# GpSimd's two-input instructions of the product-key stage, cut into 4 and 12 pieces

## The chip, the cores and the metric

The kernel runs on one core of a Trainium2 chip. Five engines take part: TensorE (PE: matrix products; PEld is its weight loading), VectorE (DVE), ScalarE (ACT), GpSimd (POOL) and SyncE (SP, which here only issues transfers). The metric is the device time of one execution in microseconds; the number that counts is the median of several runs.

## The reference, cut to what matters

Two transformer-like blocks are computed one after the other for 512 tokens of width 1024. The change touches only the last layer, the product-key ("PEER") layer. With `hn` the normed tokens, it is:

```python
idx, gate = ...                  # per token 8 heads x 16 of 16384 experts, and a softmax weight for each
u = expert_down[ib]              # one row of 1024 per chosen expert
act = gelu(einsum('bld,blhkd->blhk', hb, u))
coef = gb * act                  # gb: the gates
vv = expert_up[ib]
out = einsum('blhk,blhkd->bld', coef, vv)
h = h + out
```

## The kernel before, in words

The layer is not computed by gathering rows, except for 128 of the 512 tokens. For the other `DTOK` = 384 tokens ("dense") the whole table of 16384 experts goes through TensorE in 64 blocks of 256 experts, and the gates are spread to a dense array, zero where an expert was not chosen. So there are two passes of 64 blocks, counted by one index `q` from 0 to 127:

- The down pass (`q` under `PAIRS` = 64): the scores of 256 experts for 384 tokens, then Gelu by ACT, stored to DRAM as `a`. Beside it DVE chooses the experts of all tokens (`Selection`, lines 3427 and 3431 are its two-input steps), TensorE and ACT spread the gates, and they are stored to DRAM as `g`.
- The up pass (block `b = q - PAIRS`): `a` is loaded back, multiplied with the gates, and the product weighs the rows of the up table: 36 matmuls a block that add up in PSUM over all 64 blocks.

Beside both passes the 128 remaining tokens go the other way: GpSimd issues an indirect transfer per chosen expert (line 3629, 128 for each table), and DVE takes a row at a time: `dot` tasks (line 3835) in the down pass, `acc` tasks (line 3846) in the up pass.

TensorE works with a float32 number as two parts, a rounded high part (`fp32r`) and the low part that is left. So each table block of 2 x 1024 columns in `raw` (a ring of 3) is cast to `high` by ACT (line 3732, two halves) and subtracted to `low` by `low_half` (line 3535, two halves). Who makes which half: GpSimd both halves of the first blocks (`q < early`), then the second half of each block up to `q` = 63; DVE the rest, in the up pass all. A semaphore counts finished halves.

In the up pass one block goes through this chain, each arrow a wait:

- SP loads `a` of block b into one of two tiles (line 3605), once DVE has finished the low part `c_low` of block b-2. Every fourth block a load of gates (line 3596) stands ahead of it.
- GpSimd multiplies the tile of 128 x 768 with the gates in place (line 3644): `product`. After it, and only after it, GpSimd issues the row transfers due at this block. Its loop is one block ahead: at index `q` it forms the product of block `q - 63`.
- ACT casts the product to `c_high` (line 3791), in its order behind the two casts of the table block.
- DVE subtracts to `c_low` (line 3802). Its order in a block is written out: two low halves, then `c_low`, then the `acc` rows of the block.
- TensorE starts the block when `high`, `low`, `c_high` and `c_low` are there (lines 3704 to 3707). ACT casts the table block after next when TensorE is done with a block, since `high` and `low` are two deep.

An earlier part of the kernel already cuts its GpSimd subtractions: `Feed.pool` (line 731) makes four instructions of 32, 256 or 512 columns, by `LOW_PARTS = 4`, the constant that the change uses too.

Of the kernel before, what the change touches and what calls it, by code (L numbers as in the profile page):

```python
# [15 lines left out]
ALU = mybir.AluOpType  # L16
ACT = mybir.ActivationFunctionType
F32 = mybir.dt.float32
# [6 lines left out]
D = 1024  # L25
# [453 lines left out]
LOW_PARTS = 4  # L479
# [2782 lines left out]
DTOK = DENSE * P  # L3262
PAIRS = PEER_KEYS // 2
PEER_BLOCKS = 2 * PAIRS
PR_RAW = 3
G_TOK = 4
G_GROUPS = DTOK // G_TOK
G_BATCH = 16
# [193 lines left out]
def peer_experts(nc, io, hn, hnT, h, ident, found, late, table, a_dram, g_dram, h_dram, out):  # L3462
# [18 lines left out]
    with Stage(nc, "peer") as st:  # L3481
        raw, raw_in = table.raw, table.raw_in
        high = st.sb("high", [P, 2, 2 * D], F32R)
        low = st.sb("low", [P, 2, 2 * D], F32R)
# [13 lines left out]
        g_tile = spread[:, 0:6 * D].rearrange("p (s n k t) -> p s n k t", s=2, n=G_BATCHES, k=G_KEYS)  # L3498
        a_tile = spread[:, 6 * D:6 * D + 4 * DTOK].rearrange("p (s j t) -> p s j t", s=2, j=2)
# [7 lines left out]
        low_done_pool = st.sem("low_done_pool")  # L3507
        high_done, low_done, scored, summed, gelu_done = (
            st.sem(x) for x in ("high_done", "low_done", "scored", "summed", "gelu_done"))
# [4 lines left out]
        product_done, c_high_done, c_low_done, tile_summed, added, stored = (  # L3514
            st.sem(x) for x in ("product_done", "c_high_done", "c_low_done", "tile_summed", "added", "stored"))
# [15 lines left out]
        def low_half(engine, q, half):  # L3531

            cols = slice(half * D, (half + 1) * D)
            engine.wait_ge(high_done, 2 * q + half + 1)
            return engine.tensor_tensor(low[:, q % 2, cols], raw[:, q % PR_RAW, cols],  # L3535
                                        high[:, q % 2, cols].bitcast(F32), ALU.subtract)

        def low_made(engine, q, half):

            if half == 0 and q < PAIRS and q >= early:  # L3540
                engine.wait_ge(low_done, q - early + 1)
            elif q < PAIRS:
                engine.wait_ge(low_done_pool, 2 * q + half + 1 if q < early else early + q + 1)
            else:
                engine.wait_ge(low_done, PAIRS - early + 2 * (q - PAIRS) + half + 1)

        def lows_made(engine, q):
            if q < PAIRS:
                low_made(engine, q, 0)
            low_made(engine, q, 1)  # L3550
# [8 lines left out]
        with nc.Block() as block:  # L3559
# [55 lines left out]
            @block.gpsimd  # L3615
            def _(pool):
                def gather(n):
                    table, which = (io["peer_down_2"][0], 0) if n < PEER_SLOTS else (
                        io["peer_up_t"].rearrange("k p d -> (k p) d"), 1)
                    slot = n % PEER_SLOTS  # L3620
                    if n == 0:
                        pool.wait_ge(select.selected, 1)
                        pool.tensor_copy(row_idx[:, :, :], select.row_f[:, :, :]).then_inc(idx_done, 1)
                        pool.wait_ge(idx_done, 1)
                    if n >= ROW_RING:
                        pool.wait_ge(row_used, n - ROW_RING + 1)
                    elif n == DENSE + 1:
                        pool.wait_ge(h_out, 16)
                    pool.indirect_dma_start(  # L3629
                        rows[n % ROW_RING], None, table,  # L3630
                        bass.IndirectOffsetOnAxis(ap=row_idx[:, which, slot:slot + 1], axis=0)
                    ).then_inc(row_in[n % ROW_RING], 16)

                done = 0
                for q in range(PEER_BLOCKS):
                    for half in (0, 1) if q < early else (1,) if q < PAIRS else ():
                        low_half(pool, q, half).then_inc(low_done_pool, 1)
                    b = q - PAIRS + 1
                    if 0 <= b < PAIRS:
                        g = 2 * b // G_KEYS  # L3640
                        pool.wait_ge(a_in[b % 2], 16 * (b // 2 + 1))
                        pool.wait_ge(g_in[g % 2], 16 * (g // 2 + 1))
                        first = 2 * b - g * G_KEYS
                        pool.tensor_tensor(  # L3644
                            a_tile[:, b % 2, :, :].rearrange("p j (n t) -> p j n t", t=G_BATCH),
                            a_tile[:, b % 2, :, :].rearrange("p j (n t) -> p j n t", t=G_BATCH),
                            g_tile[:, g % 2, :, first:first + 2, :].rearrange("p n j t -> p j n t"),
                            ALU.mult).then_inc(product_done, 1)
                    while done < n_rows and (row_at[done - ROW_RING] + 1 if done >= ROW_RING else
                                             rows_chosen + 2) <= q:  # L3650
                        gather(done)
                        done += 1

            @block.tensor
            def _(pe):
# [19 lines left out]
                for q in range(PAIRS):  # L3675
                    tasks = [t for t in plan[q] if t[0] == "g" or (t[0] == "finish" and t[1] >= 1)]
                    d_high, d_low = (buf[:, q % 2, :].rearrange("p (j k c) -> p j k c", j=2, k=KD)
                                     for buf in (high, low))
                    for j in range(2):
                        tile = 2 * q + j  # L3680
                        pe.wait_ge(high_done, tile + 1)
                        if tile >= 4:
                            pe.wait_ge(gelu_done, tile - 3)
                        out_t = ps[:, tile % 4, 0:DTOK]
                        for k in range(KD):
                            pe.matmul(out_t, d_high[:, j, k, :], hn_high[:, k, 0:DTOK], start=(k == 0), stop=False)  # L3686
                            pe.matmul(out_t, d_high[:, j, k, :], hn_low[:, k, 0:DTOK], start=False, stop=False)  # L3687
                            if k % 2 and tasks and not (j == 0 and k == 1):
                                kind, i, *n = tasks.pop(0)
                                if kind == "finish":  # L3690
                                    turn(i - 1)
                                else:
                                    spread_group(group_no[("g", i, n[0])])
                        low_made(pe, q, j)
                        for k in range(KD):
                            last = pe.matmul(out_t, d_low[:, j, k, :], hn_high[:, k, 0:DTOK], start=False,  # L3696
                                             stop=(k == KD - 1))
                        last.then_inc(scored, 1)
                    assert not tasks
# [260 lines left out]
def second_block(nc, io, x, h_dram, ident, out, dbg=None):  # L3960
# [10 lines left out]
    with Stage(nc, "b2") as st:  # L3971
# [265 lines left out]
        with Stage(nc, "peerbuf") as s1:  # L4237
            hn = s1.sb("hn", [P, NT, D])
            hnT = split_of(s1, "hnT", [P, KD, SEQ])
            found = (s1.sb("found", [P, NT, 2 * PEER_HEADS, PEER_TOP]),  # L4240
                     s1.sb("found_at", [P, NT, 2 * PEER_HEADS, PEER_TOP], U32))
            late = s1.sb("late", [P, NT, LATE, PEER_KEYS])
            table = TableRing(io, s1)
            query_scores(nc, io, x, hn, hnT, ident, *found, late, table)
            peer_experts(nc, io, hn, hnT, x, ident, found, late, table, a_dram, g_dram, hd_dram, out)
# [113 lines left out]
```

## Time and profile before

| | us |
|---|---|
| median of 3 runs | 4220.21 |
| lowest, highest | 4218.74, 4221.72 |
| the profiled execution, its own time | 4209.08 |
| its span in the trace | 4207.3 |
| PE busy in the span | 3960.0 (94%) |
| DVE busy | 2969.1 (71%) |
| POOL busy | 1265.1 (30%), 810 instructions |

The span is what the trace covers; 1.8 us of the profiled execution lie around it. Times in the rows below are microseconds from the start of the span. An engine's time "busy" counts an instruction from its start to its end, and an instruction that is held up after its start counts as busy too. A row "x4" of the timeline merges four instructions that follow each other; its duration is that of all four.

### The profile page before, as it was taken

What the parts mean: (1) busy time and instruction counts of PE and PEld (TensorE: products, weight loads), DVE (VectorE), ACT (ScalarE), POOL (GpSimd) and SP (SyncE); (2) the same over time, 40 slices, a digit from 0 to 9 for tenths busy, and PEclk for the clock granted to TensorE, in tenths of its full rate; (3) what the DMA queues carried; (4) which work ended last, traced back from release to release, by engine and by line L of the source; (5) the groups of instructions that cost most, each with busy time, mean ns of one, the idle gap of its engine ahead of it and who ended that gap; (6) DMA issues with size and microseconds to landing.
All of it is one profiled execution on the core that took longest, in us unless ns stands there. A gap on an engine that the chain in (4) does not pass through costs nothing. (4 is left out here: it accounts for less than half of the span.)

```text
span 4207.3 us, 57881 instructions
## 1 busy us (share of the span) xinstructions
PE 3960.0 (94%) x21653; PEld 3137.9 (75%) x21653; DVE 2969.1 (71%) x3695; ACT 2282.9 (54%) x2941; POOL 1265.1 (30%) x810
## 2 busy tenths in 40 slices
PE   8999699999999999999699789898989999999999
PEld 7888466666666666666579777777889999988887
DVE  4365588888888888888445442443899777788885
ACT  4443367776777767767344335332349998333332
POOL 3221200000001000000233232422454566767662
PEclk9999799999999999999799899998999999999999
DMA  3231599999999999999323431522367999999995
GB/s 103 81 101 54 212 355 376 370 365 371 368 380 378 370 369 377 372 368 359 123 93 108 134 98 63 177 76 86 111 206 237 344 345 352 358 360 370 366 370 184
DMA packets 297523, 1081.91 MB, mean 257 GB/s; under 512 B 23314, under 2 KB 165394, under 8 KB 249720
## 3 DMA queue, kind: packets, MB, share of 16 engines
q1 hardware_dynamic: 256776, 936.23, 59.6%
q0 software_dynamic: 40560, 143.16, 9.3%
q8 instruction: 120, 1.97, 0.2%
q14 instruction: 67, 0.55, 0.0%
HBM read 1001.31 MB, written 77.97 MB: 257 GB/s over the span
## 5 line engine op out<-in xcount | busy, mean ns | idle before, releaser
L1948 ACT CAST moe_expert_high<-moe_expert_raw 128x2048 fp32r<-128x2048 f32 x570 | 974.5, 1760 | 369.5 <-DMA moe_expert_raw<-in_w_up_blocks 121.2
L1717 DVE TENSOR_TENSOR moe_expert_low<-moe_expert_raw,moe_expert_high 128x2048 fp32r<-128x2048 f32 x380 | 817.4, 2198 | 155.2 <-ACT moe_expert_high L1948 154.5
L3732 ACT CAST peer_high<-peerbuf_table_raw 128x1024 fp32r<-128x1024 f32 x256 | 256.4, 1051 | 439.1 <-PE peer_ps L3715 288.0
L731 POOL TENSOR_TENSOR branches_proj_low<-branches_proj_raw,branches_proj_high 128x512 fp32r<-128x512 f32 (+2 forms) x220 | 285.5, 1329 | 582.6 <-ACT branches_proj_high L707 551.0
L1835 POOL DMA_INDIRECT scratch_h<-ffn_result,ffn_y_rows x16 | 51.8, 3240 | 1230.6 <-DVE ffn_result L1987 1230.6
L1717 DVE TENSOR_TENSOR ffn_expert_low<-moe_expert_raw,moe_expert_high 128x2048 fp32r<-128x2048 f32 (+1 forms) x192 | 362.7, 1930 | 60.1 <-ACT moe_expert_high L1948 59.5
L3686 PE MATMUL peer_ps<-peerbuf_hnT_high,peer_high 128*128 128x384 f32 x1024 | 352.7, 344 | 5.2 <-ACT peer_high L3732 5.2
L3535 DVE TENSOR_TENSOR peer_low<-peerbuf_table_raw,peer_high 128x1024 fp32r<-128x1024 f32 x185 | 259.2, 1429 | 127.0 <-ACT peer_high L3732 126.9
L3687 PE MATMUL peer_ps<-peerbuf_hnT_low,peer_high 128*128 128x384 f32 x1024 | 345.2, 337 | 0.0
L1877 PE MATMUL ffn_gate_p<-moe_expert_high,ffn_x_high 128*66 128x512 f32 (+1 forms) x768 | 284.2, 377 | 1.2 <-DVE ffn_x_low L2017 1.2
L1878 PE MATMUL ffn_gate_p<-moe_expert_high,ffn_x_low 128*66 128x512 f32 (+1 forms) x768 | 283.2, 375 | 0.0
L1877 PE MATMUL ffn_up_p<-moe_expert_high,ffn_x_high 128*66 128x512 f32 (+1 forms) x768 | 282.6, 374 | 0.0
L1878 PE MATMUL ffn_up_p<-moe_expert_high,ffn_x_low 128*66 128x512 f32 (+1 forms) x768 | 282.2, 374 | 0.0
L1904 PE MATMUL ffn_down_p<-moe_expert_high,ffn_t_high 128*66 128x512 f32 x704 | 279.8, 397 | 0.0
L1906 PE MATMUL ffn_down_p<-moe_expert_high,ffn_t_low 128*66 128x512 f32 x704 | 277.6, 394 | 0.0
L3535 POOL TENSOR_TENSOR peer_low<-peerbuf_table_raw,peer_high 128x1024 fp32r<-128x1024 f32 x71 | 184.6, 2606 | 220.3 <-ACT peer_high L3732 220.2
L3715 PE MATMUL peer_ps<-peer_high,peerbuf_hnT_high 128*128 128x512 f32 x768 | 238.5, 392 | 8.8 <-DVE peerbuf_hnT_low L3802 3.9
L3715 PE MATMUL peer_ps<-peer_low,peerbuf_hnT_high 128*128 128x512 f32 x768 | 237.4, 390 | 0.0
L3715 PE MATMUL peer_ps<-peer_high,peerbuf_hnT_low 128*128 128x512 f32 x768 | 237.3, 390 | 0.0
L3696 PE MATMUL peer_ps<-peerbuf_hnT_high,peer_low 128*128 128x384 f32 x1024 | 201.2, 337 | 6.6 <-DVE peer_low L3535 5.4
L731 POOL TENSOR_TENSOR mix_proj_mix_low<-mix_proj_mix_raw,mix_proj_mix_high 128x512 fp32r<-128x512 f32 (+2 forms) x96 | 109.8, 1176 | 319.8 <-ACT mix_proj_mix_high L707 319.8
L3686 PEld LDWEIGHTS peer_ps<-peerbuf_hnT_high,peer_high 128*128 128x128 f32 x1024 | 194.8, 190 | 5.4 <-ACT peer_high L3732 5.4
(563 smaller groups left out, 9285.1 us busy)
## 6 DMA issues: line engine op xcount, KB each, us to landing
moe_expert_raw<-in_w_gate_blocks SPq DMA_DIRECT2D x80, 2048.0 KB, 9.6
moe_expert_raw<-in_w_up_blocks SPq DMA_DIRECT2D x80, 2048.0 KB, 9.0
moe_expert_raw<-in_w_down_blocks SPq DMA_DIRECT2D x80, 2048.0 KB, 9.8
peerbuf_table_raw<-in_peer_down_t SPq DMA_DIRECT2D x64, 1024.0 KB
peerbuf_table_raw<-in_peer_up_t SPq DMA_DIRECT2D x64, 1024.0 KB
branches_proj_raw<-in_w_in SPq DMA_DIRECT2D x36, 1024.0 KB, 5.5
scratch_a<-peer_gelu SPq DMA_DIRECT2D x64, 384.0 KB
scratch_g<-peer_spread SPq DMA_DIRECT2D x24, 1024.0 KB
```

Source lines behind the costliest of these rows:

```text
L731: ins = pool.tensor_tensor(low[:, part], raw[:, part], high[:, part].bitcast(F32), ALU.subtract)
L1717: return engine.tensor_tensor(self.half_of(self.low, q, h), self.half_of(self.raw, q, h), self.half_of(self.high, q, h).bitcast(F32), ALU. ...
L1877: pe.matmul(out, x_high[:, k, 0:CAP], hi[:, k, :], start=(k == 0), stop=False)
L1878: pe.matmul(out, x_low[:, k, 0:CAP], hi[:, k, :], start=False, stop=False)
L1904: pe.matmul(down_p[:CAP, cols], t_high[:, s, t, 0:CAP], hi[:, t, cols], start=(c == 0 and t == 0), stop=False)
L1906: pe.matmul(down_p[:CAP, cols], t_low[:, s, t, 0:CAP], hi[:, t, cols], start=False, stop=False)
L1948: act.copy(half_of(high, q, h), half_of(raw, q, h)).then_inc(high_done, 1)
L3535: return engine.tensor_tensor(low[:, q % 2, cols], raw[:, q % PR_RAW, cols], high[:, q % 2, cols].bitcast(F32), ALU.subtract)
L3686: pe.matmul(out_t, d_high[:, j, k, :], hn_high[:, k, 0:DTOK], start=(k == 0), stop=False)
L3687: pe.matmul(out_t, d_high[:, j, k, :], hn_low[:, k, 0:DTOK], start=False, stop=False)
L3715: last = pe.matmul(ps[:, 2 * t + half, :], lhs, right[:, q % 2, cols], start=(b == 0 and j == 0 and c == 0 and right is high), stop=(b == ...
L3732: act.copy(high[:, q % 2, cols], raw[:, q % PR_RAW, cols]).then_inc(high_done, 1)
```

## The change

Two instructions of GpSimd are divided. A low half of 1024 columns becomes four instructions of 256 columns, each a subtraction as before; the semaphore is raised after the last. The product of a block, 2 x 24 x 16 elements in a partition, becomes twelve instructions of 2 x 2 x 16 (64 elements), and the semaphore is raised after the last. The waits ahead of them, the order of the work and the halves that DVE makes stay as they are.

```diff
+        def low_half_in_parts(engine, q, half):
+
+            engine.wait_ge(high_done, 2 * q + half + 1)
+            step = D // LOW_PARTS
+            for first in range(half * D, (half + 1) * D, step):
+                cols = slice(first, first + step)
+                last = engine.tensor_tensor(low[:, q % 2, cols], raw[:, q % PR_RAW, cols],
+                                            high[:, q % 2, cols].bitcast(F32), ALU.subtract)
+            return last
...
-                        low_half(pool, q, half).then_inc(low_done_pool, 1)
+                        low_half_in_parts(pool, q, half).then_inc(low_done_pool, 1)
...
-                        pool.tensor_tensor(
-                            a_tile[:, b % 2, :, :].rearrange("p j (n t) -> p j n t", t=G_BATCH),
-                            a_tile[:, b % 2, :, :].rearrange("p j (n t) -> p j n t", t=G_BATCH),
-                            g_tile[:, g % 2, :, first:first + 2, :].rearrange("p n j t -> p j n t"),
-                            ALU.mult).then_inc(product_done, 1)
+                        whole = a_tile[:, b % 2, :, :].rearrange("p j (n t) -> p j n t", t=G_BATCH)
+                        gate = g_tile[:, g % 2, :, first:first + 2, :].rearrange("p n j t -> p j n t")
+                        for n in range(0, DTOK // G_BATCH, 2):
+                            ins = pool.tensor_tensor(whole[:, :, n:n + 2, :], whole[:, :, n:n + 2, :], gate[:, :, n:n + 2, :],
+                                                     ALU.mult)
+                        ins.then_inc(product_done, 1)
```

## Rows read from the trace of the kernel before

**Rows 1.** Busy time by stretch: stretch, length, engines (instructions), granted clock, DMA share, GB/s.

```profile
3023.00:3273.00 250.00, 236.01 (x1381) 233.96 (x1381) 236.45 (x474) 164.71 (x342) 125.87 (x60) 0.96 0.67 224
3273.00:3667.00 394.00, 393.41 (x2468) 392.82 (x2468) 288.64 (x401) 300.69 (x727) 251.26 (x151) 1.00 0.98 351
...
3681.90:4105.10 423.20, 418.05 (x1838) 344.06 (x1838) 368.16 (x272) 142.87 (x154) 284.01 (x164) 1.00 0.96 366
```

**Rows 2.** Groups by line in 3681.9 to 4105.1: busy us, mean ns, idle before.

```profile
L3715 PE MATMUL peer_ps<-peer_high,peerbuf_hnT_high 128*128 128x512 f32 x614 | 189.7, 390 | 5.1 <-DVE peerbuf_hnT_low L3802 3.9 <-ACT peer_high L3732 1.2
...
L3535 DVE TENSOR_TENSOR peer_low<-peerbuf_table_raw,peer_high 128x1024 fp32r<-128x1024 f32 x102 | 141.4, 1427 | 14.4 <-ACT peer_high L3732 14.4
...
L3644 POOL TENSOR_TENSOR peer_spread<-peer_spread 128x768 f32<-128x768 f32 x50 | 109.2, 2185 | 103.3 <-DMA peer_spread<-scratch_a 102.6 <-issue 0.2
...
L3629 POOL DMA_INDIRECT top_h<-in_peer_up_t,peer_row_idx x65 | 94.4, 1453 | 17.3 <-issue 15.7
L3629 POOL DMA_INDIRECT peerbuf_hn<-in_peer_up_t,peer_row_idx x49 | 80.4, 1640 | 9.8 <-issue 6.7
```

**Rows 3.** Line 3846 alone (the acc rows on DVE), same stretch.

```profile
3681.90:4105.10 423.20, 183.41 (x119) 1.00 0.96 366
```

**Rows 4.** Waits in that stretch: total us, times, longest.

```profile
ACT peer_high L3732 <- PE peer_ps L3715: 236.0, 51, 10.5
POOL peer_spread L3644 <- DMA peer_spread<-scratch_a: 102.6, 26, 8.8
```

**Rows 5.** Timeline of POOL, two products: start, us, instruction, idle before.

```profile
3875.12 1.85 POOL L3644 TENSOR_TENSOR peer_spread<-peer_spread 128x768 f32<-128x768 f32 x1 [6.74 <-DMA peer_spread<-scratch_a]
...
3880.92 2.19 POOL L3644 TENSOR_TENSOR peer_spread<-peer_spread 128x768 f32<-128x768 f32 x1
```

**Rows 6.** Timeline of DVE around the same two products.

```profile
3877.87 0.96 DVE L3802 TENSOR_TENSOR peerbuf_hnT_low<-peer_spread,peerbuf_hnT_high 128x768 fp32r<-128x768 f32 x1 [4.03 <-ACT peerbuf_hnT_high L3791]
3878.75 1.28 DVE L3846 SCALAR_TENSOR_TENSOR top_h<-peerbuf_hn,peer_dots,top_h 128x1024 f32<-128x1024 f32 x1
3880.13 1.28 DVE L3846 SCALAR_TENSOR_TENSOR top_h<-top_h,peer_dots 128x1024 f32<-128x1024 f32 x1
3881.33 4.00 DVE L3535 TENSOR_TENSOR peer_low<-peerbuf_table_raw,peer_high 128x1024 fp32r<-128x1024 f32 x2
...
3891.50 2.35 DVE L3535 TENSOR_TENSOR peer_low<-peerbuf_table_raw,peer_high 128x1024 fp32r<-128x1024 f32 x2
```

**Rows 7.** Timeline of ACT, the cast after the first of these products.

```profile
3877.00 0.84 ACT L3791 CAST peerbuf_hnT_high<-peer_spread 128x768 fp32r<-128x768 f32 x1 [4.68 <-POOL peer_spread L3644]
```

**Rows 8.** Timeline of POOL elsewhere: cut subtractions that nothing held up.

```profile
411.31 2.81 POOL L731 TENSOR_TENSOR mix_proj_mix_low<-mix_proj_mix_raw,mix_proj_mix_high 128x256 fp32r<-128x256 f32 x4 [10.90 <-ACT mix_proj_mix_high L707]
...
2129.08 0.89 POOL L731 TENSOR_TENSOR branches_proj_low<-branches_proj_raw,branches_proj_high 128x32 fp32r<-128x32 f32 x4 [4.23 <-ACT branches_proj_high L707]
...
2698.74 6.28 POOL L731 TENSOR_TENSOR branches_proj_low<-branches_proj_raw,branches_proj_high 128x512 fp32r<-128x512 f32 x5 [4.14 <-ACT branches_proj_high L707]
```

**Rows 9.** Timelines of POOL and DVE: four pieces of 512 columns beside two-input work.

```profile
2361.86 7.99 POOL L731 TENSOR_TENSOR branches_proj_low<-branches_proj_raw,branches_proj_high 128x512 fp32r<-128x512 f32 x4 [11.14 <-ACT branches_proj_high L707]
...
2360.74 1.23 DVE L2298 TENSOR_TENSOR top_h<-top_h,ssd_norm_ssq 128x1024 f32<-128x1024 f32 x1
2362.00 2.23 DVE L2303 TENSOR_TENSOR top_h<-top_h,ssdbuf_gain_row 128x1024 f32<-128x1024 f32 x1
```

**Rows 10.** Timelines of POOL and DVE: four pieces of 32 columns beside two-input work.

```profile
67.75 1.57 POOL L731 TENSOR_TENSOR mix_proj_mix_low<-mix_proj_mix_raw,mix_proj_mix_high 128x32 fp32r<-128x32 f32 x4 [3.89 <-ACT mix_proj_mix_high L707]
...
65.74 3.26 DVE L2087 SCALAR_TENSOR_TENSOR conv_acc<-conv_padded,b_cols,conv_acc 128x528 f32<-128x528 f32 x4
```

**Rows 11.** Timelines of POOL and DVE in the selection: a whole low half beside two-input work.

```profile
3096.23 3.13 POOL L3535 TENSOR_TENSOR peer_low<-peerbuf_table_raw,peer_high 128x1024 fp32r<-128x1024 f32 x1 [3.53 <-ACT peer_high L3732]
...
3097.02 4.49 DVE L3427 TENSOR_TENSOR peer_match<-peer_partf,peer_iota 128x2048 f32<-128x2048 f32 x1
3101.54 2.29 DVE L3431 TENSOR_TENSOR peer_match<-peer_match,peer_ixf 128x2048 f32<-128x2048 f32 x1
```

## The prediction, as it was put on record

> **What bounds the kernel now.** Read the busy times by stretch first [rows 1]. From 3273 to 3667 (the down pass) TensorE is busy 393.4 of 394.0 us, in the up pass 418.1 of 423.2. Both are TensorE's own pace, so GpSimd matters only where its results come late. The selection before them, 3023 to 3273, is nearer to DVE: 236.5 of 250.0 us, with 14.0 us in which TensorE is idle.
>
> The up pass deserves the closer look. Its 1838 matmuls are 51 blocks of 36; a block takes 423.2 / 51 = 8.30 us, of which TensorE works 8.20. The waits [rows 4] say the same from the other side: ACT waits 236.0 us for TensorE, GpSimd 102.6 us for the load of `a`. GpSimd's slack is thus 2.0 us a block. The groups [rows 2] give what fills the rest of its 8.30 us: a product of 2.19, and 114 row transfers, 2.24 a block, that are busy 174.8 us and have 27.1 us of idle time ahead of them, together 3.96 a block.
>
> **How GpSimd and DVE hold each other up.** This decides the case, and the timeline shows it. The product at 3875.12 ran alone and took 1.85 [rows 5]. The next one began at 3880.92, while DVE was in an acc row that ended at 3881.41 [rows 6]; it took 2.19, that is 0.34 longer. And the pair of low halves that DVE began at 3881.33 took 4.00 where the same pair took 2.35 at 3891.50 [rows 6]: DVE stood 1.65 us, about a product. So one two-input instruction at a time runs on the two engines, and each lets the other finish. That is DVE's cost today: in the up pass its low halves take 1.427 us in the mean [rows 2] against 1.175 alone, its acc rows 1.54 (183.4 / 119) [rows 3] against 1.28 [rows 6]; 102 x 0.25 + 119 x 0.26 = 57 us. TensorE loses little by it: 5.1 us idle in all [rows 1].
>
> **The pieces alone.** Four pieces of 32 columns take 0.89, four of 256 take 2.81, five of 512 take 6.28 (1.26 each) [rows 8]. From 32 to 256 columns a piece grows by (2.81 - 0.89) / 4 = 0.48 for 224 columns, 2.14 ns a column; a piece of 64 is 0.22 + 32 x 0.00214 = 0.29, less the tail that only the last piece shows: I take 0.28. Twelve are 3.4 us, against 1.85 for the whole [rows 5]. Bounds: 12 x 0.22 = 2.7 (no cost for the columns over 32), and 12 x 0.70 = 8.4 (a piece of 256 each); 64 lies next to 32.
>
> **The pieces beside DVE.** A whole product waits for one DVE instruction at most. Cut, it can be passed at each seam. Four pieces of 512 took 7.99 beside a DVE that always had work [rows 9], against 4 x 1.26 = 5.02: each piece waited 0.74, and DVE's instruction of 1.23 took 2.23. They took turns, one for one. Four pieces of 32 took 1.57 beside DVE instructions of 0.8, against 0.89 alone [rows 10, 8]. They began at 67.75, DVE's last at about 68.2, and it ended at 69.00. In strict turns one piece goes ahead of that last one and three follow it, to 69.00 + 3 x 0.22 = 69.66; they were through at 69.32, so two had gone by at the seam. 64 columns are nearer to 32 than to 512: I take two pieces a turn, and keep one a turn as the upper bound, and no waiting at all as the lower.
>
> The Trainium skill has a rule on this: "SBUF — State Buffer", section "SBUF: two separate sides", says that GpSimd and a DVE instruction with two SBUF inputs share a port pair as an exclusive lock, and whoever starts first keeps it for the whole instruction. Rows 5, 6 and 9 agree (1.65 us stood against a 1.85 us product); by the rule the pieces of 32 columns [rows 10] should have gone one a turn as well, and did not. By it the sum would be the upper bound below, one a turn.
>
> **A block of the up pass after the change.** Count from the end of one product. ACT starts `c_high` 0.03 later and takes 0.84 [rows 7, 5]; DVE starts `c_low` 0.9 after the product (3876.97 to 3877.87) and takes 0.96 [rows 6]. Then come its acc rows, 119 / 51 = 2.33 of them [rows 3] at 1.28 to 1.38 from start to start [rows 6], 3.1 us, and the two low halves of the next block, 2.35. DVE is through at 0.9 + 0.96 + 3.1 + 2.35 = 7.3 us, and its next step, the next `c_low`, waits for the next product. GpSimd issues its row transfers meanwhile and starts that product at 4.0. From there to 7.3 DVE still has the end of an acc row and two low halves to do: three seams. At two pieces each, six pieces have gone by 7.3; they push DVE back by some 0.4. The other six follow alone, 6 x 0.28 = 1.7. The product ends at 9.4, and the cycle closes: 9.4 to 9.5 us a block. It exceeds TensorE's 8.20, so the bound passes from TensorE to the loop of product, `c_high`, `c_low` and DVE's own order. What the slack of 2.0 us covered is used up by the 1.5 us of the pieces alone; the seams come on top.
>
> - Two a turn: 9.5 - 8.30 = 1.2 us x 51 blocks = +61 us.
> - One a turn: three pieces by 7.3, nine left at 2.5: 7.3 + 0.4 + 2.5 = 10.2 to 10.3; 2.0 x 51 = +102 us.
> - No waiting: 4.0 + 3.4 = 7.4 us, under 8.20; TensorE stays the bound.
>
> The last ten blocks, after 4105, have no row transfers left to issue; GpSimd starts a product as soon as its load is there, and I cost them at nothing. That cover gone, they would add 10 x 1.2 = 12 us, which the upper bound of the range holds.
>
> **The low halves.** In the down pass a half becomes 2.81 in place of about 2.4, with up to three DVE instructions let in between. GpSimd is busy 251.3 of 394.0 us there [rows 1] and TensorE is idle 0.6 us: hidden, 0. In the selection it can go either way. At 3096.23 a whole half made DVE's line 3427 take 4.49 instead of about 2.29 [rows 11], on the stretch where DVE is nearly always busy; in pieces some of that wait falls under one-input work of DVE. Against it, a half whose four pieces each let an instruction of 2.3 us pass is finished up to 4 x 2.3 - 2.2 = 7 us later. The gain is bounded by TensorE's 14.0 us of idle time, the loss I bound with as much; nearest to the one row, a single wait of 2.2 us, I take -2.
>
> **Sum.** 61 - 2 = +59 us on the profiled execution's 4209.1 (span 4207.3 and 1.8 around it): 4268. The profiled one is 11 us under the median of the runs, 4220.2; on that the forecast is 4279.
>
> **Rivals.**
>
> - *One piece a turn.* The four pieces of 512 speak for it [rows 9], the pieces of 32 against it [rows 10]. +102 - 2 = +100: 4320.
> - *TensorE's cover holds.* The pieces slip in between DVE's instructions and a cycle stays under 8.2. For it speaks that DVE, let go earlier, is idle more often and then holds up nobody. Then only products that come late by their load cost: about every fourth block, after the load of gates, as at 3875.12 with 6.74 us of waiting [rows 5], 13 blocks x up to 1.5 us. Between 0 and +19, say +9: 4229. Half of this case lies within 0.2% (8.4 us, about what a measurement here can tell from no change), half beyond.
> - *Faster.* DVE's 57 us of standing behind products shrinks to a piece at a time, so low halves and `c_low` come earlier. It decides from the point where a cut product ends no later than a whole one, which needs DVE idle for nearly all twelve pieces. TensorE has 5.1 us to give back here and 14.0 in the selection, so -19 at most, -10 likely: 4210. Against it: DVE has 7.3 us of work and waiting in a cycle of 8.3.
>
> **Chances and range.** Two a turn 0.42, one a turn 0.22, cover holds 0.20 (half of it slower, half the same), faster 0.13; 0.03 for costs above these. Slower by over 0.2%: 0.42 + 0.22 + 0.10 + 0.03 = 0.77; same 0.10; faster 0.13. The likeliest is two a turn, 4279; its own range, from 9.2 to 9.9 us a block by the uncertainty of a piece (0.25 to 0.30) and of what a seam lets by, is 4264 to 4300. The range for all: down to 4218, which leaves out the faster case and little else, up to 4325, one a turn with a few us; under 0.2 is outside.
>
> **What the profile after would show.** Right: 768 instructions at the product's line, 0.25 to 0.30 us from start to start where DVE is idle; from first to last piece 5 us and more in the up pass; TensorE busy about 85 to 90% there, waiting for `c_low`; GpSimd's wait for the load of `a` nearly gone, ACT's wait for the product gone up; DVE's low halves and acc rows near 1.18 and 1.28 us. Down pass as before. Wrong: TensorE still near 99% in the up pass (the seams cost less than the three I count, or row transfers get shorter), or a first-to-last time over 6.5 us (one a turn or worse, or pieces dearer than 0.28). A granted clock that falls in the up pass would add to either, and stands in no term.

## The result, and the profile after

The changed kernel takes 4282.1 us (median of 4 runs, 4276.7 to 4284.2); the kernel before, run beside it, 4220.7 (4218.7 to 4221.7). The ratio is 1.0147, 95% interval 1.0128 to 1.0167: slower by 61 us. The profiled execution of after took 4283.3 (span 4281.5).

Read first where the time went. The windows of after show the first 20 blocks of the down pass and blocks 2 to 52 of the up pass (columns as in [rows 1], the engines in the order PE, PEld, DVE, ACT, POOL):

```profile
3027.50:3225.90 198.40, 187.94 (x1079) 185.80 (x1080) 191.03 (x428) 117.13 (x235) 123.70 (x131) 0.96 0.64 211
...
3691.40:4187.10 495.70, 436.38 (x1837) 346.64 (x1837) 333.46 (x272) 142.96 (x154) 465.21 (x732) 0.98 0.85 313
```

The up stretch has as many blocks as the one of [rows 1], and the same matmuls. That one holds blocks 1 to 51; by TensorE's records blocks 2 to 52 of before took 423.2 us as well. They now take 495.7, 9.72 us a block in place of 8.30. TensorE is idle for 59.3 us of it (5.1 before); GpSimd, at 284.0 before, is busy 465.2 of 495.7. The first 20 blocks of the down pass went from 201.1 us to 198.4. The last eleven blocks of the up pass (53 to 63) took 89.7 us from the start of their first matmul to that of their last, 89.5 before. So all of the loss is in the up pass, and only while row transfers are still issued.

The groups of after by line in the up stretch answer to [rows 2]:

```profile
L3657 POOL TENSOR_TENSOR peer_spread<-peer_spread 128x64 f32<-128x64 f32 x617 | 341.3, 588 | 3.3 <-DMA peer_spread<-scratch_a 2.5
L3726 PE MATMUL peer_ps<-peer_high,peerbuf_hnT_high 128*128 128x512 f32 x612 | 195.0, 400 | 58.4 <-DVE peerbuf_hnT_low L3813 58.4
L3535 DVE TENSOR_TENSOR peer_low<-peerbuf_table_raw,peer_high 128x1024 fp32r<-128x1024 f32 x102 | 132.9, 1341 | 0.0
L3639 POOL DMA_INDIRECT top_h<-in_peer_up_t,peer_row_idx x65 | 71.9, 1106 | 17.3 <-issue 15.7
L3639 POOL DMA_INDIRECT peerbuf_hn<-in_peer_up_t,peer_row_idx x50 | 53.3, 1066 | 10.1 <-issue 6.9
L3813 DVE TENSOR_TENSOR peerbuf_hnT_low<-peer_spread,peerbuf_hnT_high 128x768 fp32r<-128x768 f32 x51 | 48.9, 960 | 154.4 <-ACT peerbuf_hnT_high L3802 154.4
```

A piece counts 588 ns in the mean, where 0.28 us is its pace alone: the rest is standing behind DVE. DVE's line for the low halves shows the other side, 1.341 us each where it had 1.427. The acc rows (line 3857 alone, same stretch) have 159.7 us for 119, 1.34 each, 1.54 before [rows 3]:

```profile
3691.40:4187.10 495.70, 159.74 (x119) 0.98 0.85 313
```

The waits of after in the stretch (total us, times, longest), beside [rows 4]:

```profile
ACT peerbuf_hnT_high L3802 <- POOL peer_spread L3657: 336.4, 51, 7.5
DVE peerbuf_hnT_low L3813 <- ACT peerbuf_hnT_high L3802: 154.4, 51, 3.6
PE peer_ps L3726 <- DVE peerbuf_hnT_low L3813: 58.4, 45, 1.9
...
POOL peer_spread L3657 <- DMA peer_spread<-scratch_a: 2.5, 1, 2.5
```

The bound has changed. Before, ACT waited for TensorE (236.0 us) and GpSimd for the load of `a` (102.6). Now GpSimd hardly waits (2.5), ACT waits for GpSimd, DVE for ACT, TensorE for DVE: the order of the chain product, `c_high`, `c_low`, matmul, each with 45 to 51 of the 51 blocks. At the head of the chain stands GpSimd, whose own work now fills the block: 6.63 us in the mean from a product's first piece to its last, and 3.08 from there, over the row transfers, to the next product, together 9.71.

One block of the timelines, GpSimd first, then DVE:

```profile
3864.38 0.97 POOL L3639 DMA_INDIRECT peerbuf_hn<-in_peer_up_t,peer_row_idx  x1
3865.65 1.26 POOL L3639 DMA_INDIRECT peerbuf_hn<-in_peer_up_t,peer_row_idx  x1 [0.30 <-issue]
3866.93 7.56 POOL L3657 TENSOR_TENSOR peer_spread<-peer_spread 128x64 f32<-128x64 f32 x12
```

```profile
3867.76 2.90 DVE L3857 SCALAR_TENSOR_TENSOR top_h<-top_h,peer_dots 128x1024 f32<-128x1024 f32 x2 [0.47 <-DVE top_h L3857]
3870.58 2.60 DVE L3535 TENSOR_TENSOR peer_low<-peerbuf_table_raw,peer_high 128x1024 fp32r<-128x1024 f32 x2
3875.38 0.96 DVE L3813 TENSOR_TENSOR peerbuf_hnT_low<-peer_spread,peerbuf_hnT_high 128x768 fp32r<-128x768 f32 x1 [2.20 <-ACT peerbuf_hnT_high L3802]
```

The twelve pieces take 7.56 us from first to last here. The same product in windows cut at DVE's instructions, line 3657 alone (the count takes in every piece that touches the window):

```profile
3866.90:3869.20 2.30, 2.27 (x4) 1.00 1.02 392
3869.20:3870.70 1.50, 1.50 (x3) 1.00 1.04 421
3870.70:3872.00 1.30, 1.30 (x2) 1.00 0.50 202
3872.00:3873.30 1.30, 1.30 (x2) 1.00 0.02 6
3873.30:3874.50 1.20, 1.19 (x5) 1.00 0.55 72
```

While the two low halves run (3870.58 to 3873.18) one piece gets through for each, and it takes 1.30 us. Behind the last low half the pieces follow at their own pace, four in the 1.16 us up to 3874.49 (the fifth of the row is the end of the one that was held), while DVE stands for `c_high`. By the records of blocks 2 to 52 the number depends on the kind of seam, a seam being the place where one DVE instruction ends and the next can start. Between two acc rows, where the next one starts 0.10 us after the end of the last, two pieces pass (at 50 of 51 seams). From an acc row to a low half, and between the two low halves, where the next one starts 0.08 us before that end, one passes (at 50 and at 51 of 51).

### The profile page after: what moved, and what is told of

The parts are those of the page before. It is cut to its first block and busy times, and to the rows that moved or that the text cites. A ratio compares the mean times of both kernels' runs of the same rounds, so it can differ in the third digit from the quotient of the medians.

```text
span 4281.5 us, 58798 instructions
## 1 busy us (share of the span) xinstructions
PE 3980.0 (93%) x21653; PEld 3142.8 (73%) x21653; DVE 2905.2 (68%) x3695; ACT 2278.7 (53%) x2941; POOL 1539.6 (36%) x1727
## 5 line engine op out<-in xcount | busy, mean ns | idle before, releaser
L1835 POOL DMA_INDIRECT scratch_h<-ffn_result,ffn_y_rows x16 | 67.3, 4203 | 1219.1 <-DVE ffn_result L1987 1219.1
L3657 POOL TENSOR_TENSOR peer_spread<-peer_spread 128x64 f32<-128x64 f32 x768 | 411.1, 571 | 26.4 <-DMA peer_spread<-scratch_a 25.6
L3535 DVE TENSOR_TENSOR peer_low<-peerbuf_table_raw,peer_high 128x1024 fp32r<-128x1024 f32 x185 | 235.2, 1298 | 118.1 <-ACT peer_high L3743 117.6
L3544 POOL TENSOR_TENSOR peer_low<-peerbuf_table_raw,peer_high 128x256 fp32r<-128x256 f32 x284 | 243.4, 889 | 181.1 <-ACT peer_high L3743 180.9
L3726 PE MATMUL peer_ps<-peer_high,peerbuf_hnT_high 128*128 128x512 f32 x768 | 244.0, 399 | 63.0 <-DVE peerbuf_hnT_low L3813 59.3
L3802 ACT CAST peerbuf_hnT_high<-peer_spread 128x768 fp32r<-128x768 f32 x64 | 53.4, 835 | 355.9 <-POOL peer_spread L3657 350.2
```

The lines of the kernel that those rows point to most:

```text
L3657: ins = pool.tensor_tensor(whole[:, :, n:n + 2, :], whole[:, :, n:n + 2, :], gate[:, :, n:n + 2, :], ALU.mult)
L3726: last = pe.matmul(ps[:, 2 * t + half, :], lhs, right[:, q % 2, cols], start=(b == 0 and j == 0 and c == 0 and right is high), stop=(b == ...
```

## The experiments

"Product" below is the time from a product's first start to its semaphore and "block" the length of a block, means of blocks 2 to 52 of the profiled execution. The window shown is that of these blocks (51, from TensorE's first matmul of block 2). Ratios are against the kernel before on the same chip. The low halves are whole in e2 to e7, e10 and e11.

**One part alone.** `e1_low_cut` keeps the cut low halves and the whole product; `e2_prod12` the reverse.

```diff
-                        for n in range(0, DTOK // G_BATCH, 2):
+                        for n in range(0, DTOK // G_BATCH, 24):      # e1, slices of 24
...
-                        low_half_in_parts(pool, q, half).then_inc(low_done_pool, 1)
+                        low_half(pool, q, half).then_inc(low_done_pool, 1)      # e2
```

> The low halves in four pieces, the product whole. Theory (seams): the loss comes from the product alone, since its pieces let DVE's instructions in at every seam; the cut low halves are hidden: 4214 to 4224, within 4 us of before. Rival (low halves): the cut halves finish late in the selection and the down pass and carry part of the 61 us: 4235 or more.

> The product in twelve, the low halves whole. Seams: all of the loss, 4275 to 4290, the up pass at 9.7 us a block. Low halves: 4260 or less.

e1 takes 4208.7 us against 4219.0, ratio 0.9981 (0.9966 to 0.9995). e2: 4283.8, 1.0148 (1.0125 to 1.0170). First 20 blocks of the down pass and up stretch of e1, then the up stretch of e2:

```profile
3031.90:3229.60 197.70, 187.33 (x1078) 185.63 (x1079) 189.75 (x428) 117.30 (x235) 131.07 (x131) 0.96 0.64 211
...
3692.90:4119.30 426.40, 420.08 (x1838) 345.03 (x1837) 367.53 (x271) 142.66 (x153) 281.01 (x165) 1.00 0.95 362
```

```profile
3691.90:4189.80 497.90, 437.71 (x1837) 347.85 (x1836) 335.73 (x273) 144.90 (x156) 466.65 (x738) 0.98 0.85 312
```

The whole loss is the product's, 9.76 us a block. The cut low halves alone are a small gain, and e1 is the one kernel whose interval lies wholly under the one before; the gain is more than I had expected (4214 to 4224).

**Fewer and more pieces.** The same loop in steps of 12 (two pieces), 6 (four) and 1 (24).

```diff
-                        for n in range(0, DTOK // G_BATCH, 2):
+                        for n in range(0, DTOK // G_BATCH, 12):      # e3; 6 in e4, 1 in e5
```

> The product in two pieces of 384 columns (0.98 us each by the rows of cut subtractions), low halves whole. Seams: one more DVE instruction gets in; the product ends about 3.5 us after its start and c_high is cast before DVE is through with its low halves, so TensorE stays the bound: 4212 to 4226. A rival, that any seam costs 51 blocks x 1 us: 4270.

> The product in four pieces of 192 columns (0.55 us each, 2.2 in all), low halves whole. Seams: three DVE instructions get in, each is pushed back 0.4, DVE is through at 8.5 and the last piece ends at 9.1 us in a cycle of 8.2: 4245 to 4265. Rival (length: only what the pieces take by themselves counts, 2.2 is inside the slack of 2.0 us): 4215 to 4226.

> The product in 24 pieces of 32 columns (0.21 us each, 5.0 in all), low halves whole. Seams: four pieces have gone by when DVE is through at 7.7 us of the cycle, 20 follow alone at 0.21: a cycle of 11.9, 4390 to 4420. Length alone: 4.0 + 5.0 = 9.0 us a cycle, 4255 to 4265.

e3: 4224.6, 1.0013 (1.0000 to 1.0026). e4: 4237.8, 1.0041 (1.0028 to 1.0054). e5: 4375.4, 1.0376 (1.0353 to 1.0399). The stretch of e3, of e4 and of e5:

```profile
3691.70:4119.50 427.80, 419.72 (x1837) 343.44 (x1836) 368.89 (x270) 144.34 (x153) 333.87 (x217) 1.00 0.93 358
```

```profile
3704.00:4148.70 444.70, 424.80 (x1837) 341.24 (x1835) 355.17 (x271) 145.28 (x155) 391.82 (x320) 1.00 0.91 345
```

```profile
3690.60:4272.80 582.20, 466.58 (x1837) 367.51 (x1837) 319.89 (x272) 139.16 (x152) 554.26 (x1346) 0.93 0.76 267
```

e3 came as expected. Twice the pieces cost 158 us where twelve cost 61, so the length of the pieces alone (4255 to 4265) is far out; but the seams were to give 4390 to 4420, and the block was 11.41 us and not 11.9. e4 missed what both sides expected: four pieces with a DVE instruction let in at most of their seams cost 19 us and not 25 to 45. The product was 4.66 us and the block 8.72: the slack still covers a good part of that.

**Fewer two-input columns on DVE.** `e6_short_acc` keeps the twelve pieces and shortens each acc row to 16 of its 1024 columns, which leaves the other columns of the gathered tokens' sum out.

```diff
-                            dve.scalar_tensor_tensor(h[:, DENSE, :], rows[n % ROW_RING], dots[...],
-                                                     h[:, DENSE, :], ALU.mult, ALU.add).then_inc(row_used, 1)
+                            dve.scalar_tensor_tensor(h[:, DENSE, 0:16], rows[n % ROW_RING][:, 0:16], dots[...],
+                                                     h[:, DENSE, 0:16], ALU.mult, ALU.add).then_inc(row_used, 1)
```

> Twelve pieces, low halves whole, and DVE's acc rows shortened to 16 of 1024 columns (that part of the sum of the 128 gathered tokens is left out). Seams: DVE is through at about 4.5 us after a product's end, the next product starts at 4.0, so at most one instruction gets in: 4.0 + 3.4 + 0.5 = 7.9 us, under TensorE's 8.2: 4205 to 4230. Rival (length, or the row transfers between the products): the loss stays, 4265 or more.

4219.7, 1.0010 (0.9996 to 1.0025). Its stretch:

```profile
3690.30:4123.40 433.10, 421.41 (x1837) 342.78 (x1836) 241.60 (x269) 145.35 (x154) 380.75 (x719) 1.00 0.93 356
```

Every piece is still there, and the loss is gone: 8.49 us a block, a product of 4.95 in place of 6.63. So the pieces cost by what DVE has to do meanwhile, not by themselves. The time came as expected, the product did not: it was to take 3.9 us, but in 37 of 51 blocks the two low halves still run beside it.

**A late product that is not cut.** `e7_long` has the whole product and 14 memsets of one column of a spare tile behind it, ahead of the semaphore; they turned out to last 0.53 us and not the 1.5 that was meant, so `e10_long40` and `e11_long96` followed with 40 and 96 of them (1.4 and 3.2 us; the spare tile there is of bytes, in e7 of float32). A memset has no input, and beside those of e11 DVE's low halves run undisturbed (two in 2.35 us at 3866.12, what they take alone): this is filler that makes the semaphore late and no seam.

```diff
-                        for n in range(0, DTOK // G_BATCH, 2):
-                            ins = pool.tensor_tensor(whole[:, :, n:n + 2, :], ...)
+                        ins = pool.tensor_tensor(whole, whole, gate, ALU.mult)
+                        for n in range(N_IDLE):
+                            ins = pool.memset(scrap[:, b % 2, n:n + 1], 0)
                         ins.then_inc(product_done, 1)
```

> The product whole, low halves whole, but after each product 14 memsets of one column on GpSimd ahead of the semaphore, about 0.1 us each, so that the product is done some 1.5 us later with no seam in it that a DVE subtraction of 1.2 us could use. Seams: 2.2 + 1.5 + 4.0 = 7.7 us a cycle, TensorE stays the bound but for products whose load comes late: 4218 to 4238. Length: 4265 or more, as with twelve pieces.

> The product whole as before, and behind each one 40 memsets of one column on GpSimd ahead of the semaphore. In the run with 14 of them they lasted only 0.53 us; 40 should last some 1.5 us, what the twelve pieces add when they run alone (3.4 - 1.85). Theory (the loop of product, c_high, c_low and row transfers becomes the bound only once it exceeds the block's 8.3 us, and the pieces' own length does not do that): product to semaphore 2.2 + 1.5 = 3.7, row transfers 3.1 to 3.9, together 6.8 to 7.6 us, under 8.3, so 4216 to 4228. Rival (the pieces' own length alone is a good part of the 61 us): 4240 and more.

> The same with 96 memsets: product to semaphore about 2.2 + 3.6 = 5.8 us, uncut, nearly the 6.6 us that the twelve pieces take from first to last. Theory (what costs is how late the product is done in its loop, whatever makes it late): 5.8 and 3.1 to 3.9 of row transfers are 8.9 to 9.7 us a block against 8.3, 51 blocks, so 4250 to 4290. Rival (it is the turns themselves, DVE being held again and again by pieces, that cost; a late product alone is covered): 4216 to 4230.

e7: 4220.8, 1.0011 (0.9997 to 1.0025). e10: 4231.1 against 4218.2, 1.0029 (1.0015 to 1.0043). e11: 4243.9, 1.0056 (1.0035 to 1.0077). The stretch of e10 and of e11:

```profile
3694.79:4136.23 441.44, 424.51 (x1838) 347.60 (x1836) 372.57 (x271) 143.86 (x153) 351.02 (x2183) 0.98 0.92 348
```

```profile
3693.20:4146.80 453.60, 426.56 (x1838) 343.08 (x1836) 382.44 (x271) 146.03 (x155) 407.64 (x5098) 1.00 0.90 342
```

Both miss what was expected. e10, at 3.49 us of product, was to be free and costs 13 us: the corner is not sharp. GpSimd still waits 62.4 us, at 15 of its products, for the load of `a`. From product to product it takes 10.1 to 14.5 us at every fourth block (5, 9 and so on to 53, by the records), where a load of gates stands ahead of that of `a`. Before has these late blocks too, 10.8 to 15.0 us, and makes up for them with 25 of 51 blocks at 4.5 to 7.0 us; in e10 only ten are that short, and the mean is over the block's pace of before. e11 reaches 5.36 us and not 5.8, and 8.89 a block. Its +26 us lies below my range and beyond the rival's: lateness alone does cost, without a cut.

**The low halves.** `e8_low8` cuts them in eight, `e9_low_late` leaves them whole in the first 20 blocks and cuts them in four from there on; both have the whole product.

```diff
-            step = D // LOW_PARTS
+            step = D // (2 * LOW_PARTS)      # e8
...
+                        (low_half if q < 20 else low_half_in_parts)(pool, q, half).then_inc(low_done_pool, 1)      # e9
```

> The low halves in eight pieces of 128 columns (0.41 us each by the rows), the product whole. Seams: if the gain of four pieces comes from DVE's two-input steps of the selection standing 0.5 us at a time instead of 2.2, eight pieces give about the same gain or 1 to 2 us more: 2 to 8 us under before. Rival (more pieces, later halves): the halves end later and TensorE waits for them, 4 us or more over e1.

> The low halves whole in the first 20 blocks, which the selection overlaps, cut in four from block 20 on, the product whole. If the gain of the cut halves lies in the selection, as the idle times of TensorE say, nothing is left of it: within 3 us of before. If it lies in the main part of the down pass: as e1, 5 to 10 us under before.

e8: 4219.8, 1.0003 (0.9991 to 1.0015). e9: 4211.6, 0.9991 (0.9980 to 1.0002). The first 20 blocks of e8 and of e9:

```profile
3035.90:3243.30 207.40, 190.47 (x1078) 188.13 (x1079) 199.65 (x425) 117.17 (x235) 143.31 (x243) 0.95 0.59 197
```

```profile
3020.90:3222.10 201.20, 188.33 (x1079) 186.63 (x1080) 195.45 (x426) 117.55 (x235) 101.87 (x50) 0.96 0.64 211
```

From TensorE's first matmul of block 0 to that of block 20, whole halves took 201.1 or 201.2 us in the profiled executions of before, e2 to e6, e9 and e11, but 205.0 and 205.3 in e7 and e10; four pieces took 197.7 (e1) and 198.4 (after), eight 207.4. Four pieces gain some 3 us there, where e9 has whole halves and the 201.2 of before. Eight pieces lose 6.3 us against the 201.1, in one execution, although e8's time as a whole is level; that is what the rival said, but not for its reason. Its reason was a half that is finished later. The trace of e8 shows a DVE instruction that is not let in (GpSimd's timeline, then DVE's):

```profile
3042.62 20.17 POOL L3544 TENSOR_TENSOR peer_low<-peerbuf_table_raw,peer_high 128x128 fp32r<-128x128 f32 x48
...
3044.44 18.50 DVE L3406 CAST peer_ixf<-peerbuf_found_at 128x256 f32<-128x256 uint32 x1
```

This cast has one input and takes 0.49 us in the mean of the first 20 blocks of before. In e8 it stood through 44 of the 48 pieces that followed each other without a gap, and ended when they did; in e1 the same cast took 2.77, in after 2.76. DVE's two-input steps do the opposite. Lines 3427 and 3431 together are busy 44.0 us in the first 20 blocks of before, 38.3 in e1, 36.9 in e8, and DVE's low halves 23.7, 17.5 and 17.3. So cutting shortens the two-input steps and lengthens the casts, and with eight pieces the casts outweigh it: DVE is busy 199.7 us there, 195.3 before, 189.8 in e1. That TensorE's 6.3 us come from this is argued from DVE's busy time, not shown by a run of its own.

e9's ratio does not tell its two answers apart. By the medians it is 7 us under before, which would fit the other answer, though its first 20 blocks are those of before: where the rest of e1's gain comes from is not shown.

**All products in one table**, by how late the semaphore comes:

| kernel | product, us | block, us | ratio |
|---|---|---|---|
| before | 2.18 | 8.30 | 1 |
| e7, whole and 14 memsets | 2.65 | 8.41 | 1.0011 |
| e3, two pieces | 3.19 | 8.39 | 1.0013 |
| e10, whole and 40 memsets | 3.49 | 8.66 | 1.0029 |
| e4, four pieces | 4.66 | 8.72 | 1.0041 |
| e6, twelve, acc rows cut | 4.95 | 8.49 | 1.0010 |
| e11, whole and 96 memsets | 5.36 | 8.89 | 1.0056 |
| after, twelve pieces | 6.63 | 9.72 | 1.0147 |
| e5, 24 pieces | 8.33 | 11.41 | 1.0376 |

Cut and uncut products stand in one order, but for e7 and e3, whose blocks lie closer than those of whole products do from one kernel to the next (8.30 to 8.36). Each line is one profiled execution. From the last two lines the loop can be read off: 9.72 - 6.63 = 3.1 and 11.41 - 8.33 = 3.1 us, the time from a product's end to the next one's start. There the block is product plus 3.1; further up it bends over into TensorE's pace. Only e6 lies under the curve, and in it DVE has less to do as well.

## Why the prediction was right, and where its sizes were off

The mechanism was as put down: pieces and DVE's two-input instructions hold each other up at every seam, the product comes late, and the bound passes from TensorE to the chain that GpSimd heads. +59 us were forecast, +61 measured (54 to 70 by the interval). That the two lie so close is luck: inside the sum two terms were off, in opposite directions, and on the profiled executions, for which the sum was made, the change is +74 us (4209.1 to 4283.3).

- **The piece alone: right.** 0.28 us were taken; the records give 0.282 from start to start where nothing stands in the way.
- **DVE is through at 7.3 + 0.4 = 7.7 us: right.** 7.6 after the previous product's end. For the 0.4 the prediction gives no working. The runs do: a low half is held 0.12 us by a piece and an acc row 0.06 in the mean, 2 x 0.12 + 2.33 x 0.06 = 0.38.
- **"Two pieces a turn": mis-sized.** It holds at one of the three kinds of seam, between acc rows. At the low halves, which start before the last instruction has ended, the engines take turns one for one, 1.26 to 1.30 us for a piece that lets a half pass. So the tail alone is 2.12 us and not 1.7, 7.5 pieces' worth and not six. The step that failed was to carry [rows 10] over to the low halves: there DVE's instructions start 0.04 us after the last one's end, and two pieces do go by. The Trainium skill's "SBUF — State Buffer", section "SBUF: two separate sides", has the lock held for a whole instruction. The trace agrees in that a piece of 0.28 us which meets a DVE instruction waits for the whole of it; DVE, the other way round, is held for 0.12 us of the 0.28.
- **The next product starts at 4.0 us: mis-sized.** It starts at 3.08 in the mean. A row transfer takes 1.09 us on GpSimd, (71.9 + 53.3) / 115, where it took 1.53 before [rows 2], since DVE now stands 154.4 us for `c_high` instead of working beside it: one that starts while DVE stands takes 0.97, which is 49 of 115 now and was 9 of 114. So mostly one piece a turn, but from an earlier start: 3.08 + 4.51 beside DVE + 2.12 alone = 9.7 us, near two a turn from 4.0.
- **The cycle: 9.4 to 9.5 forecast, 9.72 measured**, +72.5 us in the stretch against +61. That the total fits nevertheless lies in the base: before's profiled execution is 11 us under its median, and whole products take 8.35 to 8.36 a block in e1, e8 and e9, where I had 8.30; (9.72 - 8.36) x 51 = 69.
- **The low halves: -2 forecast; -2.7 in the first 20 blocks, -3.4 in e1.** The size fits, the mechanism in part: DVE's two-input steps do stand less. But the wait that was to fall under one-input work costs there too, where that work is a cast, and this is the loss that shows at eight pieces.
- **The blocks behind the row transfers at nothing: right**, 89.7 against 89.5 us for the last eleven (92.4 in e2). The prediction calls the blocks after 4105 ten; they are twelve, which touches only the upper bound of its range.
- **The signs.** TensorE is busy 88% of the stretch, GpSimd's wait for `a` is gone and ACT's for the product is up, as foretold. Low halves and acc rows are at 1.34 us each and not at 1.18 and 1.28. A first-to-last time over 6.5 us was named as a sign of one a turn or worse; it is 6.63, and one a turn is what two of the three kinds of seam show.

Of the rivals, one a turn (4320) was right about the low halves and wrong about the start; "TensorE's cover holds" describes e3. Still open: why two pieces pass at some seams, since DVE's instructions in [rows 9] follow each other as those of [rows 10] do, and there pieces of 512 columns passed one at a time; and why e1 is 8 us faster by its ratio when its first 20 blocks account for 3.4. The profiled executions, whose code is the same up to there, begin the down pass anywhere from 3021 to 3040 us, and e1's interval reaches to 0.9995.

## What to carry to other kernels

An instruction on an engine that shares something with a busy neighbour loses its turn at each of its seams: cut it only if what it gives the neighbour (here 0.2 us an acc row) is on the path and its own lateness is not. Before cutting, add up what its engine has to do in a block, with an instruction of the neighbour at each seam, against the pace of the engine that bounds the stretch; the slack is used up gradually and not at a threshold, because late loads and early ones don't even out. Look at the neighbour's one-input instructions as well: a cast may not be let in at the seams at all. And test the lateness by itself with filler that is not cut: it tells the price of being late from the price of the seams.

## What the runs showed of the hardware that was not expected

- A DVE cast with one input is not let in between GpSimd's pieces while these follow each other without a gap: 18.50 us in e8 beside 44 pieces of 0.42, 2.77 in e1, where it is 0.49 in the mean before.
- A piece holds DVE up for its columns alone, not for the fixed part below. The second of two low halves, 1.224 us alone, takes 1.271, 1.341, 1.617 and 2.039 beside pieces of 32, 64, 192 and 384 columns (e5, after, e4, e3; medians): 2.2 ns a column.
- GpSimd's row transfers are longer beside a busy DVE: 1.53 us in the mean before, 1.09 in after; the one at 3864.38, while DVE stood for `c_high`, took 0.97.
- A piece has a fixed part: 0.212 us from start to start for 32 columns (e5), 0.282 for 64, so 2.2 ns a column and 0.14 for the instruction.
- A one-column memset on GpSimd took 0.035 us from one to the next (1.40 for 40), a quarter of that fixed part.
- The granted clock of TensorE has a mean of 0.98 in the stretch of after (59.3 us idle) and 0.93 in that of e5 (115.6), 1.00 in before (5.1). Idle time alone does not tell it: e10 has 0.98 with 16.9 us, e11 1.00 with 27.0. TensorE's busy time is longer too, 436.4 and 466.6 us against 418.1, in blocks that were waiting for GpSimd anyway; part of that is not the clock's, since e11 has 426.6 at 1.00.
